# A hybrid decoder trunk: one 512-column group for the 4-tile MLP stage, and work moved at the layer change

**Profiler page.** How to read it: one execution, slowest core, us unless ns; L and a number is a source line. 1 busy time by engine, 2 the same in 40 slices (tenths; PEclk the granted TensorE clock), 3 DMA queues, 4 the chain that set the end, 5 groups by cost and what they waited for, 6 DMA issues and landing times.

```text
span 1549.6 us, 29684 instructions; the slowest of 8 cores (1529.2 to 1549.6 us)
## 1 busy us (share of the span) xinstructions
PE 1459.0 (94%) x9434; PEld 885.9 (57%) x9434; DVE 981.5 (63%) x2124; ACT 633.3 (41%) x1316; POOL 287.6 (19%) x432
## 2 busy tenths in 40 slices
PE   5688989999999999799999999999998999989997
PEld 4455656567665655456656665656555555545554
DVE  3885768688784754656778675767666764643213
ACT  2232425345443533434435434425336244444343
POOL 5212211121111122211211111111112111112111
PEclk9677889999999999999999999999999999999999
DMA  9978889966797679999755598555567665579982
GB/s 170 187 125 124 165 138 222 174 95 135 126 223 131 124 107 164 172 215 227 146 92 127 103 213 177 114 82 124 82 150 194 119 124 83 105 149 213 141 128 77
DMA packets 168345, 223.33 MB, mean 144 GB/s; under 512 B 7070, under 2 KB 141442, under 8 KB 168194
## 3 DMA queue, kind: packets, MB, share of 16 engines
q0 software_dynamic: 135232, 131.09, 58.7%
q1 hardware_dynamic: 32962, 90.34, 18.2%
HBM read 309.68 MB, written 42.80 MB: 227 GB/s over the span
## 4 chain that ended last, share of the span: by engine, by line
PE 79%; DVE 7%; issue 6%; DMA 4%; ACT 2%; POOL 1%; DVEq 0%; ACTq 0%; POOLq 0%; SPq 0%
PE ps L1016 28%; PE ps L1001 26%; PE ps L727 11%; PE ps L930 8%; PE ps L781 3%; DMA Win<-w_in 2%; DVE acc L1349 2%; PE ps L836 1%; DVE xn L1362 1%; DMA hd<-uv 1%; DVE XF L1557 1%; PE ps L914 1%; DMA XM<-xin 0%; DVE th L1445 0%; ACT rlt L1259 0%
## 5 line engine op out<-in xcount | busy, mean ns | idle before, releaser
L1001 PE MATMUL ps<-h2T,W 128*128 128x384 bf16 (+1 forms) x3328 | 511.0, 309 | 6.8 <-ACT rlt L1234 6.7
L1016 PE MATMUL ps<-W,aT 128*128 128x512 bf16 x2176 | 498.7, 384 | 7.1 <-DVE XF L1557 5.8
L1001 PEld LDWEIGHTS ps<-h2T,W 128*128 128x128 bf16 x3328 | 325.1, 99 | 162.0 <-issue 15.8
L1349 DVE SCALAR_TENSOR_TENSOR acc<-G,cA,acc 128x256 f32<-128x256 f32 x960 | 402.6, 479 | 0.3
L1557 DVE TENSOR_TENSOR XF<-ps,XF 128x512 f32<-128x512 f32 x272 | 187.7, 690 | 289.6 <-PE ps L1016 289.0
L1016 PEld LDWEIGHTS ps<-W,aT 128*128 128x128 bf16 x2176 | 212.4, 99 | 251.7 <-issue 29.6
L1234 ACT ACTIVATE rlt<-ps 128x384 bf16<-128x384 f32 (+1 forms) x416 | 187.0, 450 | 367.1 <-PE ps L1001 365.2
L1717 POOL DMA_DIRECT2D W<-w_ff x224 | 171.0, 766 | 793.0 <-PE ps L1016 434.4
L727 PE MATMUL ps<-hT,Win 128*128 128x256 bf16 (+1 forms) x2016 | 239.3, 275 | 9.3 <-DMA Win<-w_in 4.6
L727 PEld LDWEIGHTS ps<-hT,Win 128*128 128x128 bf16 x2016 | 193.3, 100 | 53.1 <-issue 14.7
L1249 ACT ACTIVATE aT<-rlt 128x384 bf16<-128x384 bf16 (+1 forms) x416 | 194.8, 475 | 0.0
(11 more groups left out here) (125 smaller groups left out, 730.3 us busy)
## 6 DMA issues: line engine op xcount, KB each, us to landing
W<-w_ff POOLq DMA_DIRECT2D x224, 512.0 KB, 8.9
XF<-xm SPq DMA_DIRECT2D x32, 512.0 KB, 12.4
xm<-XM SPq DMA_DIRECT2D x15, 1024.0 KB, 4.5
xf<-XF SPq DMA_DIRECT2D x17, 512.0 KB, 8.9
y<-XF SPq DMA_DIRECT2D x17, 512.0 KB, 2.7
XM<-xin SPq DMA_DIRECT2D x8, 1024.0 KB, 9.7
XM<-xf SPq DMA_DIRECT2D x8, 1024.0 KB, 9.0
hd<-uv SPq DMA_DIRECT2D x11, 512.0 KB, 8.4
```

Of the source, the lines that this page charges most:

```text
L1001: ins = pe.matmul(ps[u % 2][:, 0:n], lhsT=W[uh][:, c, hc % 4 * 128:(hc % 4 + 1) * 128], rhs=h2T[:, t0:t0 + n_t, c, :], start=(c == 0), sto ...
L1016: ins = pe.matmul(ps[2 + u % 2][:], lhsT=aT[:, c, t * 128:(t + 1) * 128], rhs=W[2 + half][:, c, :], start=(c == 0), stop=(c == 7))
L1349: ins = dve.scalar_tensor_tensor(out=dst, in0=src, scalar=bcw(l, k, c), in1=dst, op0=ALU.mult, op1=ALU.add)
```

**Timings so far.**

- time, median of 3 runs: 1551.69 us
- the profiled execution's own time: 1551.22 us
- its span on the slowest core (core 3): 1549.6 us
- spans of the 8 cores: 1529.2 to 1549.6 us
- TensorE matmuls busy: 1459.0 us (94%)
- VectorE busy: 981.5 us (63%)
- ScalarE busy: 633.3 us (41%)
- GpSimd busy: 287.6 us (19%)
- chain that ended last: TensorE 79%, VectorE 7%, issue 6%, DMA 4%, ScalarE 2%

**Reference program.**

```python
z = rmsnorm(x) @ w_in                       # 1024 -> 2304, split over three mixers
ya = gelu(za_u) * spatial(layernorm(gelu(za_v)))      # within chunks of 128 rows
yb = silu(layernorm(causal_dwconv(hist_b ++ zb_a * sigmoid(zb_g), 31 taps)))
yc = zc_b * causal_dwconv(hist_c ++ zc_c * zc_x, 3 taps)
x  = x + concat(ya, yb, yc) @ w_out
x  = x + square(relu(rmsnorm(x) @ w_ff1)) @ w_ff2     # 1024 -> 4096 -> 1024
# after layer 2: y = rmsnorm(x)
# also returned: the last 30 and 2 conv rows of prompt and samples,
# and the normalised v rows of the samples
```

**Patch.**

- `groups1`: the 4-tile piece (k = 1) has one group of four tiles instead of two groups of two, so `f1` writes 512 columns; the relu buffer `rlt` is then cut in two parts of 512 columns instead of three of 384.
- `f2` of a group's first tile waits for the squares chunk by chunk, ahead of each matmul, instead of for all eight ahead of the first.
- VectorE takes the taps by the table `TAPS` in groups 0 to 5 instead of 0 to 2.
- `load_wout(1)` moves in GpSimd's queue from group 8, position C2, to group 9, position A9.
- Of the sample groups (8 and 17): TensorE's and ScalarE's part of the sample states moves behind the units of position D (ScalarE's first copies stay ahead of them); the two prompt transposes write different columns, without a wait between them; the three operations that make the v output move from `vnorm` to behind position A1.

```diff
@@ groups1 @@
-    return [(0, n)] if n <= 2 else [(0, (n + 1) // 2), ((n + 1) // 2, n // 2)]
+    return [(0, n)] if n in (2, 4) else [(0, (n + 1) // 2), ((n + 1) // 2, n // 2)]
...
+def rl_depth(k):
+
+    return (2, 512) if NTF[k] == 4 else (3, 384)
...
+def square_of(k, b, t, c):
+
+    j = 0 if t < groups1(k)[0][1] else 1
+    return [x for x in range(n1u(k)) if unit1(k, b, x)[1:] == (j, c)][0] + 1
...
@@ tensor_engine, prompt_states @@
                 ins.then_inc(S.p_sp8, 1)
-                pe.wait_ge(S.a_sp8, 2 * l + 1)
                 for c in range(2):
-                    ins = pe.transpose(ps[4][0:2, c * 128:(c + 1) * 128], CX[:, c, 256:258], ident[:])
+                    ins = pe.transpose(ps[4][0:2, 256 + c * 128:384 + c * 128], CX[:, c, 256:258], ident[:])
                 ins.then_inc(S.p_sp8, 1)
...
@@ tensor_engine, f2 @@
-                pe.wait_ge(S.a_f, b1(k) + b * n1u(k) + squares_for(k, b, t))
+                first = half == 0 and t in [t0 for t0, _ in groups1(k)]
+                if not first:
+                    pe.wait_ge(S.a_f, b1(k) + b * n1u(k) + squares_for(k, b, t))
...
                 for c in range(8):
+                    if first:
+
+                        pe.wait_ge(S.a_f, b1(k) + b * n1u(k) + square_of(k, b, t, c))
                     ins = pe.matmul(ps[2 + u % 2][:], lhsT=aT[:, c, t * 128:(t + 1) * 128], rhs=W[2 + half][:, c, :], start=(c == 0),
                                     stop=(c == 7))
...
@@ tensor_engine, order @@
                 wo(m)
+                units(units_at(m, "D"))
                 if isamp(m):
                     states(m)
-                units(units_at(m, "D"))
...
@@ scalar_engine, f1 @@
                 if u >= 3:
-                    act.wait_ge(S.a_f, u - 2)
+
+                    act.wait_ge(S.a_f, max(u - rl_depth(k)[0] + 1, b1(k)))
...
@@ scalar_engine, order (states_out is the second half of the old states) @@
                 if isamp(m):
                     states(m)
                 units(units_at(m, "D"))
+                if isamp(m):
+                    states_out(m)
                 n2s(m)
...
@@ vector_engine: vout is the last part of the old vnorm @@
-                if m is not None and m < 3:
+                if m is not None and m < 6:
                     some_taps(m, max(0, TAPS[pos] + 62 * m - taps[0]))
...
-                for pos in ("A1", "A2"):
-                    units(units_at(m, pos), m)
-                    even(m, pos)
+                units(units_at(m, "A1"), m)
+                even(m, "A1")
+                if isamp(m):
+                    vout(m)
+                units(units_at(m, "A2"), m)
+                even(m, "A2")
...
@@ gpsimd_engine, order @@
                 next_win(m, (S.p_b, 9), 6)
+                if m == 9:
+
+                    pool.wait_ge(S.p_wo, 2 * TI(m))
+                    load_wout(1)
...
-                if m == 8:
-                    pool.wait_ge(S.p_wo, 2 * TI(m + 1))
-                    load_wout(1)
                 units(units_at(m, "D"))
```

More of the change, by code:

```diff
@@ L336, in build_nc @@
         ps = [es.enter_context(nc.psum_tensor("ps%d" % i, [128, 512], F32)) for i in range(8)]
-        rl = [rlt[:, i * 384:(i + 1) * 384] for i in range(3)]
         junk = rlt[:, 0:D]
@@ L401, in bank_wo, with rl @@
             return i if m == 0 else 4 + i
+        def rl(k, u):
+            n, w = rl_depth(k)
+            return rlt[:, u % n * w:(u % n + 1) * w]
         def xmix(m, tt):
@@ L686, in sync_engine @@
                     load_gb(1, 1)
-                for pos in ("N2", "A5", "A6", "A7", "A8"):
+                for pos in ("N2", "A5", "A6", "A7", "A8", "A9", "B", "N1", "A1"):
                     units(units_at(m, pos))
@@ L691, in sync_engine @@
                     sp.dma_start(out=vs_o[ly(m), :, :], in_=gv[:, 1, :]).then_inc(S.ovs, 16)
-                for pos in ("A9", "B", "N1", "A1", "A2"):
-                    units(units_at(m, pos))
+                units(units_at(m, "A2"))
                 if m == 0:
@@ L1192, in prompt_states @@
                 act.wait_ge(S.p_nt, NC(qn1(min(m + 1, NM - 1)) + 1))
-                act.wait_ge(S.p_sp8, 2 * l + 1)
+                act.wait_ge(S.p_sp8, 2 * l + 2)
                 act.activation(out=xnf[0:30, 0:256], in_=ps[4][0:30, 0:256], func=AF.Copy, scale=0.5).then_inc(S.a_sp8, 1)
-                act.wait_ge(S.p_sp8, 2 * l + 2)
-                act.activation(out=xnf[0:2, 256:512], in_=ps[4][0:2, 0:256], func=AF.Copy).then_inc(S.a_sp8, 1)
+                act.activation(out=xnf[0:2, 256:512], in_=ps[4][0:2, 256:512], func=AF.Copy).then_inc(S.a_sp8, 1)
             def states(m):
-                n = NSS * ly(m)
                 act.wait_ge(S.p_yb, 2 * (m + 1))
@@ L1207, in states, with states_out @@
                     act.activation(out=q3([tcp, th][c][:, 480:512]), in_=CXS[:, c, :, 8:10], func=AF.Copy).then_inc(S.a_sc, 1)
+            def states_out(m):
+                n = NSS * ly(m)
                 for s4 in range(4):
@@ L1230, in f1 @@
                 if u >= 3:
-                    act.wait_ge(S.a_f, u - 2)
+                    act.wait_ge(S.a_f, max(u - rl_depth(k)[0] + 1, b1(k)))
                 if b == 0 and i < 3 and finals(k, 0) > 0:
                     act.wait_ge(S.a_zs, finals(k, 0))
-                act.activation(out=rl[u % 3][:, :n], in_=ps[u % 2][:, :n], func=AF.Relu).then_inc(S.a_rl, 1)
+                act.activation(out=rl(k, u)[:, :n], in_=ps[u % 2][:, :n], func=AF.Relu).then_inc(S.a_rl, 1)
                 if i > 0:
@@ L1248, in square @@
                 act.wait_ge(S.a_rl, u + 1)
-                act.activation(out=aT[:, hc, t0 * 128:(t0 + n_t) * 128], in_=rl[u % 3][:, :128 * n_t], func=AF.Square).then_inc(S.a_f, 1)
+                act.activation(out=aT[:, hc, t0 * 128:(t0 + n_t) * 128], in_=rl(k, u)[:, :128 * n_t], func=AF.Square).then_inc(S.a_f, 1)
             def final_sq(k, t):
@@ L1456, in vnorm, with vout @@
                                       op0=ALU.subtract, op1=ALU.mult).then_inc(S.d_vn, 1)
[L1457 to L1466, removed]
+            def vout(m):
+                l = ly(m)
+                x = XM[m % 2][:, 1, :]
+                dve.tensor_scalar(out=gv[:, 1, :], in0=gv[:, 0, :], scalar1=vst[:, 0, 6:7], scalar2=vst[:, 0, 9:10],
+                                  op0=ALU.subtract, op1=ALU.mult).then_inc(S.d_vo, 1)
+                dve.wait_ge(S.lnl, 32 * (l + 1))
+                dve.wait_ge(S.d_vo, 3 * l + 1)
+                dve.tensor_tensor(out=gv[:, 1, :], in0=gv[:, 1, :], in1=x[:, 0:512], op=ALU.mult).then_inc(S.d_vo, 1)
+                dve.wait_ge(S.d_vo, 3 * l + 2)
+                dve.tensor_tensor(out=gv[:, 1, :], in0=gv[:, 1, :], in1=x[:, 512:1024], op=ALU.add).then_inc(S.d_vo, 1)
             def yc(m):
```

**Forecast.** TensorE was taken to set the end in the 4-tile stage. Savings of 5.5 + 2.7 + 2.5 + 1 + 0.5, about 12 us, of which 10 were to reach the end, gave 1541 us, range 1533 to 1550.

**Outcome.** New time over old: 0.9972, so close to no change.

The changed kernel takes 1545.88 us (median of 22 runs), 0.9972 of the kernel before, 95% interval 0.9959 to 0.9985: 4.3 us faster (0.0028 of 1551.69 us), where about 10 were forecast. The profiled execution took 1546.89 us, its slowest core (core 6) 1545.3 us, the eight cores 1535.9 to 1545.3 us.

A forecast was written before the change was run, and what follows sets the result against it.

The forecast's parts named there:

- No wait for weights at the layer change: At the layer change: no wait for weights stands among TensorE's, so moving the w_out load should change nothing.
- 256 columns at 118 to 119 ns: 4-tile stage: 512 matmuls of 256 columns take 60 to 61 us, 256 of 512 columns at 216 ns take 55.
- The 4-tile stage: TensorE sets the end there; one group takes about 5.5 us off the path, ScalarE and VectorE having idle time.
- The moves in the sample groups: End of each layer: 2.7 us between prompt transposes, perhaps 2.5 of 3.7 for sample states, perhaps 1 for v output saved.
- Squares one by one: Second product of the MLP: awaiting squares singly saves at most the 1.1 us that TensorE waited for them.
- The way to end slower: Bursts of taps delay the second product's adds, late w_out delays layer 1's first output product; 5 us each, 1557 us.

**Why the prediction was wrong in size, and right in direction perhaps by luck.**

**The main cause.** The change gained about as much at the ends of the layers as it lost in between. In the traces, one execution of each kernel and the median of its eight cores, the two stretches that hold the sample groups became 4.2 and 5.9 us shorter. Against that the 4-tile stage became 6.2 us longer, and group 9 became 7.0 us longer, because TensorE waits there for the second w_out, 7.7 us in the mean of the cores. From group 2's output adds to the end the stretches add up to 1325.9 us instead of 1322.4. So the stretches that the change works on do not show the 4.3 us by which it was measured faster. Ahead of them the clock differs: the slowest core of the kernel before took 226.3 us up to group 2's adds, 140 us of them at a granted clock of 0.81, and that of the changed kernel 215.0 us, none of them at 0.81. Measured again beside the experiments, the kernel before took 1545.26 and 1547.77 us; the change's 1545.82 is 0.6 us above the one and 2.0 us below the other. So the forecast direction came out perhaps by luck: no run shows that the change as a whole brought the gain.

**What each part is worth.** The late w_out, which was to change nothing, pays most. With it put back the changed kernel took 1551.14 us instead of 1545.82; added to the shortened sample groups, it brought 1544.62 to 1540.03. That is 5 us by the times and 4.5 and 7.5 us in group 9. The shortened sample groups alone stayed at 1.0006 of the time before. The wide group and the tap table cost 5.8 us by the times: with them left out and the rest of the change kept, the kernel took 1540.03 us.

**No wait for weights at the layer change: the step that failed first.** The prediction looked at the waits of one core in one execution, found none for weights, and gave the w_out load no weight. Two other cores of that execution did wait there for MLP weights, 4.1 and 3.2 us. These are w_ff1 of the last MLP piece of layer 0, which in GpSimd's queue stand behind the new layer's w_in and w_out. With the sample groups shortened and nothing else changed, TensorE comes to them some 4 us earlier. The awaited load also took 38 to 52 us from issue to landing on the eight cores, where it took 26 to 39 before, and the wait was 10.7 us in the mean. With w_out behind those weights, as in the change, that load took 20 to 35 us and was in time, and the wait passes to w_out: 7.7 us in the mean. Without any load of the second w_out there is no wait for weights, and group 9 takes 81.6 us instead of 91.1. A wait costs more than its length: on the slowest core of the changed kernel the 11.3 us wait ended at 730 us, and the windows of that core (columns as in the windows with all engines) show the clock before and behind it:

```profile
715.00:720.00 5.00, 3.30 (x16) 1.26 (x13) 3.25 (x6) 0.00 (x0) 0.00 (x0) 1.00 1.07 161
...
725.00:730.00 5.00, 0.38 (x2) 0.14 (x2) 0.00 (x0) 0.00 (x0) 0.00 (x0) 0.50 1.16 160
730.00:735.00 5.00, 5.00 (x18) 1.97 (x17) 0.69 (x1) 0.00 (x0) 0.00 (x0) 0.69 1.12 162
735.00:740.00 5.00, 5.00 (x25) 2.29 (x24) 2.08 (x3) 1.87 (x3) 0.00 (x0) 1.00 0.39 65
```

After the idle stretch TensorE starts again at the lower level (0.50, 1.2 GHz) and is back at 1.00 (2.4 GHz) from 735 us on. The DMA share is 1.07 to 1.16 through the wait.

**256 columns at 118 to 119 ns: the term that was mis-sized.** The prediction divided the busy time of one line in a window by the number of its matmuls. Each of these matmuls is recorded with 269 to 273 ns, though back to back they start 109 ns apart, so the busy time of one line runs on past the start of the next line's work at the end of a unit. Beside it the prediction set a price for 512 columns from the chain, which counts from start to start. By one and the same view, the chain, the price per column is equal. The kernel before (256 columns), then the changed one (512 columns):

```profile
400.98 4.37 PE ps L1001 x40
```

```profile
395.88 5.18 PE ps L1014 x24
```

That is 109 ns and 216 ns. 512 matmuls at 109.25 ns are 55.9 us, 256 at 216 ns are 55.3: 0.6 us, not 5.5. The window's view has the same excess for the wide ones, 64 in 14.97 us or 234 ns each:

```profile
280.00:320.00 40.00, 14.97 (x64) 1.00 0.78 140
```

The Trainium skill ("TensorE: Matmul & The Clock Gate", section "Wait — 56ns, not 53.3ns?") gives the columns over 2.4 GHz plus about 2.5 ns a matmul, by which, as an estimate, 256 matmuls fewer save 0.6 us; the 109 and 216 ns of these traces agree.

**The 4-tile stage.** The prediction had it 5.5 us shorter, since ScalarE and VectorE have idle time for the wider tiles. It became 6.2 us longer, 0.6 of it already in the kernel with nothing but the moves in the sample groups (225.3 against 224.7). With two groups again, and all else of the change but the late w_out, it took 228.3 us instead of 230.9, so the wide group costs 2.6 us; without the table and the chunk-wise wait too, 225.3, so these two cost 3.0. The traces show TensorE waiting for normed tiles (6.7 us, and 3.1 and 4.2 us in the two kernels without the wide group, the table and the chunk-wise wait), the last tap of a group (2.3) and the silu behind it (1.7). That ScalarE and VectorE have idle time says nothing about when a tap or a norm is due. Nor can the table be left out: the wide group with the table for three groups alone took 1597.32 us, 1.034 of the kernel before, with 258.1 us in this stage.

**The moves in the sample groups.** The prediction added up about 6 us for the two prompt transposes, the sample states and the v output. The stretches became 4.2 and 5.9 us shorter, so this was right in kind and too small; what brought the rest was not separated. The second gain stays, for no layer's weights follow it. The first is spent in the wait that follows.

**Squares one by one.** The 1.1 us that TensorE waited for squares were called the most it could be worth. Before, all eight cores waited 1.1 to 2.6 us for them; after the change only core 6 does, 1.1 us. So the term was about right, though the slowest core does not show it.

**The way to end slower** named both places where costs came, with 5 us each: the 4-tile stage, and group 9's output product waiting for w_out. They came with 6.2 and 7.7 us. The second came as described; what was missed is that this wait replaces a longer one. The first came by another way: taps in bursts were to hold back the adds of the second product, but no wait for these adds stands in the list of the stage (0.3 us before); TensorE waited for normed tiles, a last tap and the silu instead.

**What to carry to other kernels.**

Where the weights of a new layer stream in beside those of the old one, a gain ahead of them can turn into a longer wait, and the order of the queue decides for which and how long; look at all cores before saying that nothing waits there. Price matmuls of two widths by one view, from start to start: busy time of a line divided by its count has the recorded tail of each unit's last matmul in it. Before a gain of a few us is credited to a part, add up the stretches that the change touches, and see what the clock of the slowest core was in the others. A change that halves the number of units also halves the places at which other engines' small work was hung, and that work then needs a schedule of its own.

**What was not expected of the hardware, and what stays open.**

The clock has a level between the two. In the run with one group and the short table it was 0.81 from about 430 to 590 us on six of the eight cores, with TensorE of core 3 busy all the time from 440 to 540, and group 6 took 96.3 us with no idle time of TensorE instead of 80.2; the six cores had a mean clock of 0.95. It also stood in the kernel before, on cores 2 and 3 between 39 and 212 us, and in the run without the second w_out, on cores 0 and 1 from about 128 to 289 us. The Trainium skill ("TensorE: Matmul & The Clock Gate", section "Seeing it yourself") tells of such a level, 13/16, as a limit on peak current that takes a whole die. The traces agree with the level but not with the reach: in all three kernels two cores of a die stood at 0.81 while the other two of that die stood at 1.00 or 0.50. What sets it off, no run here shows.

Open is why the awaited load of MLP weights took up to 52 us with the moves alone, where in the profiled execution of the kernel before it landed in time or up to 4.1 us late. The cores stood closer together in time there (at group 7's end 578.6 to 584.4 us, against 577.1 to 593.3 with the two late cores), and the two that were ahead waited least. That the cores slow each other's loads would fit this, but it is not shown: no run kept them apart on purpose. Open is therefore also how long group 9 of the kernel before is when its cores stand close together, and with it whether the change is faster at all. Open is, last, how the two costs of the 4-tile part divide by time: the runs' intervals overlap there, and only the traces tell them apart.
